# Norms summed tile by tile, a second stream's norm made early, another order of the weight stream, and short loops written out

## The edit

Five things are changed.

1. Norms: after the out and down products ACT squares each tile as soon as its residual is done, DVE adds the squares to a running sum (`qsum`), and PE makes one product with the ones instead of eight (`sumsum`). Ln reads the bank directly, with the mean's factor and the epsilon in the instruction; DVE makes the mean beside it. The first layer's norm (start) keeps 8 products, d1's ss1 too, but there each tile is squared and summed as it comes from the experts (`squares("scat", ...)`).
2. Stream 1's first norm, so far part of d0's ss1, is made in the second pass of the first stack, beside the down product: ACT squares, DVE adds in three instructions, PE sums in a new job ssx between the two halves of down. d0's ss1 is of stream 0 alone, and d0 begins with vv 1, which reads stream 1 alone.
3. The stream's order and the places of the modulation products: in b, ksb comes ahead of own 6 to 9; in d, own and next chunks come later, fewer at branch a, the next chunks at the convolution.
4. The two passes of b1 are written out as b0 and b1; the last group of experts is written out as y0 and y1, without the gather.
5. The output leaves in two halves; a memset of the gather's table is gone, and a copy of the layer's parameters too.

```diff
-TRIPS = {"a0": 1, "b1": 2, "d0": 1, "e0": GROUPS, "d1": 1, "e1": GROUPS}
-PHASES = ["a0", "b1", "d0", "e0", "d1", "e1"]
+PHASES = ["a0", "b0", "b1", "d0", "e0", "y0", "d1", "e1", "y1"]
+TRIPS = {ph: GROUPS - 1 if ph[0] == "e" else 1 for ph in PHASES}
...
-    m = 4 * "abc".index(site) + t // 2
-    if phase == "d0":
-        return part("own", 4 + m, half, (0, 1)) if m < 8 else part("next", m - 8, half, (0, 1))
-    return part("own", 4 + m, half, (0,)) if m < 8 else []
-
-
-def plan_up():
-
-    return each("up", FT) + each("down", KT)
+    both = (0, 1) if phase == "d0" else (0,)
+    if site == "a":
+        return run("own", (16 + t,), both)
+    if site == "b":
+        return run("own", range(24 + 2 * t, 26 + 2 * t) if t < 6 else (), both)
+    if site == "c":
+        return run("own", range(36 + 2 * t, 38 + 2 * t) if t < 6 else (), both)
+    return run("next", range(4 * t, 4 * t + 4), both) if phase == "d0" else []
...
-    out = [("kk", 0), ("kk", 1), ("ss", 0), ("vv", 0), ("ss", 1), ("vv", 1), ("swap", 0), ("qa", 0), ("swap", 1), ("khalf", 0),
+    out = [("kk", 0), ("kk", 1), ("ss", 0), ("vv", 0), ("ss", 1), ("vv", 1), ("swap", 0)] if layer else \
+        [("vv", 1), ("kk", 0), ("kk", 1), ("ss", 0), ("vv", 0), ("ss", 1), ("swap", 0)]
...
-        out += each("out", KT) + [("ss2", 0)] + plan_up()
+        out += each("out", KT) + [("ss2", 0)] + each("up", FT)
+        out += each("down", 4) + [("ssx", 0)] * (phase == "b1") + each("down", KT)[4:]
...
-        out = [("lat", 0), ("own", 4), ("own", 5), ("qsb", 0), ("own", 6), ("own", 7), ("own", 8), ("own", 9),
-               ("ksb", 0), ("low", 0), ("vsb", 0), ("gm", 0), ("gs", 0), ("wm", 0), ("ws", 0),
+    if phase[0] == "b":
+        out = [("lat", 0), ("own", 4), ("qsb", 0), ("own", 5), ("ksb", 0), ("own", 6), ("own", 7), ("low", 0), ("own", 8), ("own", 9),
+               ("vsb", 0), ("gm", 0), ("gs", 0), ("wm", 0), ("ws", 0),
...
-        def branch_chunks(b):
-            at = 4 * "abc".index(b)
-            mine = [("own", 4 + i) if i < 8 else ("next", i - 8) for i in range(at, at + 4) if i < 8 or phase == "d0"]
-            return [("gate" + b, 0)] + mine[0:1] + [("w" + b, 0)] + mine[1:2] + [("gate" + b, 1)] + mine[2:4]
-
-        out = [("kv", 0), ("qa", 0), ("qb", 0)] + branch_chunks("a") + branch_chunks("b") + each("conv", 3) + branch_chunks("c")
-        return out + each("out", 2) + [("router", 0)]
+        nexts = each("next", 4) if phase == "d0" else []
+        return [("kv", 0), ("qa", 0), ("qb", 0), ("gatea", 0), ("own", 4), ("wa", 0), ("own", 5), ("gatea", 1), ("gateb", 0),
+                ("own", 6), ("wb", 0), ("own", 7), ("gateb", 1), ("own", 8), ("conv", 0), ("conv", 1)] + nexts[:1] + \
+            [("conv", 2)] + nexts[1:] + [("gatec", 0), ("wc", 0), ("own", 9), ("own", 10), ("gatec", 1), ("own", 11),
+                                         ("out", 0), ("out", 1), ("router", 0)]
...
-            R.phase("e1", GROUPS - 1)
-            sp_.wait_ge(*R.evac("scat", KT - 1))
-            sp_.dma_start(out, X[:, :, 0:T]).then_inc(out_done, 16)
-            sp_.wait_ge(out_done, 16)
+            R.phase("y1")
+            for half in range(2):
+                sp_.wait_ge(*R.evac("scat", 4 * half + 3))
+                sp_.dma_start(out[:, 4 * half:4 * half + 4], X[:, 4 * half:4 * half + 4, 0:T]).then_inc(out_done, 16)
+            sp_.wait_ge(out_done, 32)
...
+            def sumsum(job, sums, ready):
+
+                pe.wait_ge(*ready.take())
+                product(job, 0, [(R.bank(job)[:, 0:sums.shape[1]], [(ones, sums)])])
...
-                sumsq("ss1", T)
+                if L == 0:
+                    sumsq("ss1", T, 4)
+                else:
+                    sumsum("ss1", qsum[:, 0:T], next_sum)
...
                 for half in range(2):
+                    if L and half:
+                        sumsum("ssx", h[:, 0, T:2 * T], sum_ready)
...
-                sumsq("ss1", 2 * T)
+                if layer:
+                    sumsq("ss1", 2 * T)
+                else:
+                    sumsum("ss1", qsum[:, 0:T], next_sum)
+                kv = R.chunk("kv")
+                pe.wait_ge(*R.loaded(kv))
                 for job, i in dense_jobs(layer):
...
                     down(e - 1)
-                gather(0, nt, g * P + P)
-                hidden(GROUP - 1)
-                gather(1, nt, g * P + P)
-                gather(2, nt, g * P + P)
-                down(GROUP - 1)
-                for d in range(3, KT):
-                    gather(d, nt, g * P + P)
+                if last:
+                    hidden(GROUP - 1)
+                    down(GROUP - 1)
+                else:
+                    gather(0, nt, g * P + P)
+                    hidden(GROUP - 1)
+                    gather(1, nt, g * P + P)
+                    gather(2, nt, g * P + P)
+                    down(GROUP - 1)
+                    for d in range(3, KT):
+                        gather(d, nt, g * P + P)
                 pe.wait_ge(*R.evac("ey", GROUP - 1))
...
+            def squares(job, nt, signal):
+
+                for t in range(KT):
+                    act.wait_ge(*R.evac(job, t))
+                    A(h[:, t, 0:nt], X[:, t, 0:nt], ACT.Square).then_inc(*signal.inc())
+
+            def norm_root(job, r, t):
+
+                act.wait_ge(*R.full(job))
+                A(r, R.bank(job)[:, 0:r.shape[1]], ACT.Ln, bias=const_of("eps"), scale=1.0 / D).then_inc(*norm_log.inc())
+                act.wait_ge(*norm_log.take())
+                settle(A(r, r, ACT.Exp, scale=-0.5))
+                A(t, r, ACT.Square).then_inc(*root_ready.inc())
...
-                act.wait_ge(*R.evac("down", KT - 1))
+                if L:
+                    act.wait_ge(second_in, 48)
+                    for half in range(2):
+                        A(h[:, 4 * half:4 * half + 4, T:2 * T], X[:, 4 * half:4 * half + 4, T:2 * T], ACT.Square)\
+                            .then_inc(*sq_ready.inc())
+                    norm_root("ssx", rs2[:, 1, 0:T], sq2[:, 2, 0:T])
+                    shifts(0, (1,))
+                squares("down", T, sq_ready)
...
-            def norm(job, m, r, t, nt):
+            def norm(job, m, r, t, streams):
                 dve.wait_ge(*R.full(job))
-                mean(m, R.bank(job)[:, 0:nt], D, job).then_inc(*R.freed(job))
+                dve.wait_ge(*norm_log.take())
+                mean(m, R.bank(job)[:, 0:m.shape[1]], D, job).then_inc(*R.freed(job))
                 dve.wait_ge(*R.evac(job))
                 newton(m, r, t)
                 for k in range(KT):
-                    for s in range(nt // T):
+                    for n, s in enumerate(streams):
                         STT(h[:, k, s * T:(s + 1) * T], X[:, k, s * T:(s + 1) * T], gains[:, k, s:s + 1],
-                            r[:, s * T:(s + 1) * T], ALU.mult, ALU.mult).then_inc(*h_scaled.inc())
-
-            def residual(job, tile0, streams):
...
                     ins.then_inc(*R.freed(job, t))
+                    if summed:
+                        add_square(t - 1, streams * T, summed)
+                if summed:
+                    add_square(KT - 1, streams * T, summed)
                 dve.wait_ge(*R.evac(job, KT - 1))
 
+            def add_square(k, nt, ready):
+
+                if k >= 0:
+                    dve.wait_ge(*sq_ready.take())
+                if k >= 1:
+                    to, one = qsum[:, 0:nt], h[:, 0, 0:nt] if k == 1 else qsum[:, 0:nt]
+                    settle_to(TT(to, one, h[:, k, 0:nt], ALU.add), ready if k == KT - 1 else dve_step)
+
             def first_stack(L):
...
+                if L:
+                    dve.wait_ge(second_in, 48)
+                    modulation(q2(0, "b_ada", 0, 48), q2(0, "g1", 0, 8))
+                    dve.wait_ge(*sq_ready.take(2))
+                    for n in (4, 2):
+                        settle(TT(h[:, 0:n, T:2 * T], h[:, 0:n, T:2 * T], h[:, n:2 * n, T:2 * T], ALU.add))
+                    settle_to(TT(h[:, 0, T:2 * T], h[:, 0, T:2 * T], h[:, 1, T:2 * T], ALU.add), sum_ready)
+                    norm("ssx", ms2[:, 1, 0:T], rs2[:, 1, 0:T], sq2[:, 2, 0:T], (1,))
+                else:
+                    modulation(q1(1, "b_ada", 0, 48), q1(1, "g1", 0, 8))
+                residual("down", 40, 1, next_sum)
...
-                nc.vector.memset(pk[:, :, GROUPS * P:], 0.0)```

On PE, the end of the first stack's second pass and the start of d0, before (`bank<-work,ring` are the products of down, `h,cst` the sums of squares with the ones, `h,ring` kk of d0):

```order
L579 MATMUL bank<-work,ring 128x256 x23
L579 MATMUL bank<-work,ring 128x256 [waits bank6_free,bank5_free,slot1_full,bank4_free,bank3_free]
L579 MATMUL bank<-work,ring 128x256 x31
...
L579 MATMUL bank<-work,ring 128x256 [waits slot3_full]
L579 MATMUL bank<-work,ring 128x256 x23
L579 MATMUL bank<-cst 128x1 [waits bank7_free]
...
L1023 COMPARE_AND_BRANCH
L579 MATMUL bank<-h,cst 128x512 [waits sq_ready,bank0_free]
```

(5 more changed lines are left out.)

241 lines of the change are left out of this document (121 added, 120 removed).

## What the kernel has to compute

```python
def rms_norm(x, g):
    y = x32 * lax.rsqrt(jnp.mean(x32 * x32, axis=-1, keepdims=True) + EPS)
    return (y * g.astype(jnp.float32)).astype(x.dtype)
...
mod = c_act @ w_ada[l] + b_ada[l]          # six vectors: sh1, sc1, gt1, sh2, sc2, gt2
h = rms_norm(x, g_norm1[l]) * (1.0 + sc1) + sh1
...
x = x + gt1 * (merged @ w_out[l])
h = rms_norm(x, g_norm2[l]) * (1.0 + sc2) + sh2
```

## The kernel as it stood

| what | value |
|---|---|
| median of 3 runs | 2986.44 us (2983.83 to 2987.28) |
| the profiled execution: its time, its span | 2987.87 us, 2985.9 us |
| PE busy, DVE busy, ACT busy | 2694.7 us (90%), 981.8 us (33%), 554.0 us (19%) |
| DMA over the span | 711.19 MB, mean 238 GB/s |
| phases, from the timeline | b1 first pass from 48.5, second from 527.3, d0 from 1010.6, e0 from 1661, d1 from 2144, e1 from 2521 |

### One profiled run, no edit

One profiled execution on the slowest core, in us unless ns is written; L12 is line 12 of the kernel. 1 busy time (PEld: TensorE's weight loads), 2 busy tenths in 40 slices (PEclk: granted clock), 3 DMA queues, 4 the chain that ended last, 5 costly groups with the idle time before them and its releaser, 6 DMA issues.

```text
span 2985.9 us, 29216 instructions
## 1 busy us (share of the span) xinstructions
PE 2694.7 (90%) x11552; PEld 1674.8 (56%) x11552; DVE 981.8 (33%) x2068; ACT 554.0 (19%) x1179; POOL 2.9 (0%) x8
## 2 busy tenths in 40 slices
PE   5999999899999899989997887988899897888787
PEld 4687888768888644444444342432467785233232
DVE  7522660541572245554242110110245413011011
ACT  2311120330210254310002011111344001000001
POOL 0000000000000000000000000000000000000000
PEclk8999999999999999999997999999999998999999
DMA  8614564603554210144142699999612754999998
GB/s 353 271 57 169 225 253 170 281 29 156 232 239 184 85 57 29 57 186 180 56 186 89 291 428 428 428 428 428 273 57 85 288 207 154 429 428 428 428 428 344
DMA packets 51498, 711.19 MB, mean 238 GB/s; under 512 B 5507, under 2 KB 7827, under 8 KB 8389
## 3 DMA queue, kind: packets, MB, share of 16 engines
q1 hardware_dynamic: 50886, 708.00, 57.7%
q0 software_dynamic: 512, 1.79, 0.2%
HBM read 708.72 MB, written 1.05 MB: 238 GB/s over the span
## 4 chain that ended last, share of the span: by engine, by line
PE 68%; DMA 22%; DVE 5%; ACT 3%; issue 2%; SPq 0%; DVEq 0%; PEldq 0%; ACTq 0%
PE bank L579 66%; DMA ring<-weights 22%; PE bank L578 1%; DVE ring L1333 1%; DVE work L1358 0%; DVE work L1359 0%; DVE X L1377 0%; ACT work L1064 0%; ACT work L1065 0%; ACT work L1066 0%; ACT work L1201 0%; DVE work L1415 0%; ACT h L1059 0%; DVE work L1353 0%; ACT work L1209 0%
## 5 line engine op out<-in xcount | busy, mean ns | idle before, releaser
L579 PE MATMUL bank<-h,ring 128*128 128x256 f32 (+1 forms) x3840 | 1028.7, 428 | 46.9 <-ACT h L1072 40.3
L579 PEld LDWEIGHTS bank<-h,ring 128*128 128x128 f32 x3840 | 736.8, 193 | 326.2 <-issue 203.2
L579 PE MATMUL bank<-ring,work 128*64 128x512 f32 x3072 | 690.1, 596 | 132.5 <-DMA ring<-weights 129.9
L579 PEld LDWEIGHTS bank<-ring,work 128*64 128x64 f32 x3072 | 214.2, 137 | 581.8 <-issue 416.0
L579 PE MATMUL bank<-work,ring 128*128 128x256 f32 (+1 forms) x1728 | 457.2, 422 | 17.5 <-DMA ring<-weights 16.4
L579 PEld LDWEIGHTS bank<-work,ring 128*128 128x128 f32 x1728 | 329.0, 191 | 130.9 <-issue 76.6
L579 PE MATMUL bank<-work 128*128 (+5 forms) x1312 | 221.1, 375 | 23.1 <-ACT work L1201 10.3
L1661 DVE TENSOR_TENSOR work<-bank,work 128x512 f32<-128x512 f32 x32 | 22.1, 692 | 648.6 <-ACT work L1253 648.6
L1333 DVE SCALAR_TENSOR_TENSOR ring<-ring,crow 128x1024 f32<-128x1024 f32 x192 | 228.2, 1222 | 0.3
L579 PEld LDWEIGHTS bank<-work 128*128 128x128 f32 (+2 forms) x1312 | 150.9, 181 | 86.4 <-issue 39.5
L1377 DVE SCALAR_TENSOR_TENSOR X<-bank,mod,X 128x256 f32<-128x256 f32 x152 | 68.1, 482 | 249.7 <-PE bank L579 249.1
(11 more groups left out here) (157 smaller groups left out, 1362.5 us busy)
## 6 DMA issues: line engine op xcount, KB each, us to landing
ring<-weights SPq DMA_DIRECT2D x336, 2048.0 KB, 20.0
X<-x_cols SPq DMA_DIRECT2D x1, 1024.0 KB, 18.0
X<-x_cols POOLq DMA_DIRECT2D x1, 1024.0 KB, 17.7
out<-X SPq DMA_DIRECT2D x1, 1024.0 KB, 4.8
cst<-const SPq DMA_DIRECT2D x1, 914.0 KB, 4.8
cst<-const POOLq DMA_DIRECT2D x1, 512.0 KB, 23.6
pars<-par SPq DMA_DIRECT2D x1, 275.0 KB
work<-positions POOLq DMA_DIRECT2D x1, 128.0 KB, 7.7
```

Source lines behind the costliest of these rows:

```text
L579: nc.tensor.matmul(o, l, r, start=start, stop=stop)
```

## Expected

No single engine bounds it: the weight stream bounds e1, while elsewhere PE's waits at norms and for weights add up. Terms sum to 75.75 off the profiled 2987.87, giving 2912.1, stated as 2911, range 2897 to 2935.

## Timing with the edit

Change in run time: -2.4%.

The changed kernel takes 2912.0 us (median of 4 runs, 2911.17 to 2912.62), the kernel before 2985.43 in the runs beside it: a ratio of 0.9757, 95% interval 0.9744 to 0.9769. The profiled execution took 2912.62 us, its span is 2910.4. The forecast was 2911 in a range of 2897 to 2935.

The account below looks back on a forecast made before the run.

Parts of the forecast that it names:

- phases add up: Whole kernel: a saving in b or d appears whole at the end, if the stream keeps up.
- Norms: Residual to PE's product takes 4.96 us; saves 11.6 in three ss2, 6.7 in the second pass's ss1.
- rival D: Written-out code runs cold and each new stretch stalls DVE 6.99 us, making the kernel slower; chance 2%.
- d0's ss1: Start of d0: vv 1 products begin 1.5 us behind the residual instead of 16.95; saves 15.4 us.
- ssx: Second pass, between down's halves: PE waits 6.4 us for the bank, plus 1.8 low clock; costs 8.75.
- The stream in b: Both b passes: ksb ahead of own chunks removes 6.6 us of waits and low clock after each; 10.3.
- The stream in d: d0 and d1: waits for wb, 16.4 us, go with the low clock behind them; saves 20.5.
- Router: Router to experts: only a memset of a table in d1 goes, saving .5 us (0 to 1).
- y0 and y1: Last expert groups: no gathers before scatter, sums following tiles; 7.0 us at d1's ss1, 2.2 at the end.
- A: Held chunks in b and d still keep PE waiting because releases come late; 2931 to 2941 us, chance 13%.
- B: Clock stays up over the shortened gaps at norms and ssx's wait is short; 2898 us, chance 15%.
- C: At three norms PE waits for adds late behind DVE's modulation products; 15 us, giving 2926, chance 7%.

Follow-up runs that it names:

- the experiment with the kernel before: The kernel before with only its b1 loop of two passes written out in a row; 2985.15 us, ratio 0.9995.
- the changed kernel's other profile: The changed kernel measured once more with nothing edited; 2912.76 us (2910.20 to 2915.52).

## Afterwards

### Why the prediction was right, and where only in the sum

**Where time goes.** The reading that phases add up held: the terms are found back in their own stages, and the sum of stages is the whole.

**Norms.** 5.34 in place of 4.96. From the residual to Ln were 1.77 us, not 1.61, since the sum took .74 up to Ln; and the 3.35 "from the start of Ln to that product" did not stay: it is 3.57, of which .05 is Ln, which takes .47 where it reads the bank with a bias. This is inside the stated bounds; the terms were 0.9 too much in the three ss2, .4 in ss1. In ss1 the loop has 2.6 of the 6.3 (the experiment with the kernel before), the sums the rest; I had taken the stall as gone with the jump, and it was. So rival D falls, with its rule of the stall per stretch.

**d0's ss1.** 15.4 was right for the wait. It left out that the wait's low clock goes too: .81 over 16 us before, none after. It stands in the table's row of d0 and d1.

```profile
1010.58:1026.58 16.00, 16.00 (x30) 6.91 (x31) 4.94 (x14) 6.53 (x16) 0.00 (x0) 0.81 0.01 2
```
```profile
983.18:999.18 16.00, 16.00 (x55) 10.15 (x54) 4.62 (x12) 6.29 (x14) 0.00 (x0) 1.00 0.36 132
```

**ssx.** The mechanism, its place and 6.34 of 6.4 were right, and the low clock, 1.6, nearly so (1.8). Of the other 1.3 in "up and down" 1.0 is a longer low stretch behind the first pass's ss2: the clock was .67 over the first 8 us there, .79 before.

**The stream in b.** The step that failed is "6.6 of waits and 1.8 of low clock after each: 10.3". The waits went, and the order gave 6.3: a wait of 1.1 to 1.3 us for ACT took part of their place in each pass, which I had not followed, and the clock's share was smaller (1.4 in the second pass). In the first pass of this profile a low clock at 173 us took 1.7 more, which the changed kernel's other profile does not have.

**The stream in d.** The cause was right: the waits were 16.4 and the clock behind them 1.4 + 2.0 and a little, as read. The 4.3 that the row has more are at the stages' entries, so they belong to the norms ahead of them: kk's 32 MATMULs took 17.04 us in d0 and 16.94 in d1 and take 13.90 and 15.67, 3.1 and 1.3 less. No term had this. Putting the old order back cost 22.9 in the two stages, 2.4 more than the term, by the clock.

**Router.** Forecast: nothing but a memset; 2.2 came in d0. The same stretch took 38.4 to 40.6 us in the traces of the experiments that share its code, so the change is not shown to have made it.

**y0 and y1.** "Scatter starts when ACT's copies end" was right, but the copies themselves ended later (11.0 us behind the start of the last down product, 9.5 before): the prediction did not see that PE would stand still ahead of the last down product (2.52) and run it at a lower clock. So the gathers gave .4; the sums that follow the tiles gave 5.75 of the 6.0. The output's halves gave 1.9, where 1.2 was put, and y1's gathers .8 in place of 1.0.

**Rivals.** A did not come. Of B, the clock did not stay up over shortened gaps: 3.6 us are still paid with it. C did not come as told: PE's sums start 1.0 behind the residual, so no add is late; the new small wait was for ACT's copies. D fell with the loop written out. That the sum is within 1 us is luck: errors of 3 to 4 us stood on both sides, a precision that the terms did not have.
